# Key pieces in pairs and own columns in runs of eight and six

## The chip, the cores and the metric

The kernel runs on the 8 cores of one Trainium2 chip. Every core executes the same program on its own 64 of the 512 tokens; no core talks to another. The metric is the device time of the slowest core in microseconds.

## The reference

One decoder layer of width 2048 over 512 tokens. The input is normalised and projected once; the columns of the projection go to 4 GLA heads (key width 128, value width 256) and 8 HGRN2 heads (128 and 128). Each group runs a causal gated linear attention, its heads are normalised and gated, one output projection follows, the residual is added and the result is normalised.

```python
h = rmsnorm(x, norm_w[l])
proj = h @ w_in[l]
gq, gk, gv, gg, glr, hq, hf, hi, hg = jnp.split(proj, offsets, axis=-1)
log_a = log_sigmoid(glr @ gla_w_up[l] + gla_b_up[l]) / GLA_TAU
o_a = attention(gq, gk, gv, log_a);  o_a = head_rmsnorm(o_a) * silu(gg)
f = lb + (1.0 - lb) * sigmoid(hf)
o_b = attention(hq, 1.0 - f, hi, log(f));  o_b = head_rmsnorm(o_b) * silu(hg)
x = x + concatenate([o_a, o_b]) @ w_out[l]
return rmsnorm(x, final_norm_w)
```

## The kernel before

A core sees a window of the input: its own 64 tokens first, then the tokens before them, latest first. Weights arrive as one stream of pieces of 512 KB (`make_stream`, L65). SyncE asks for them in that order (L377), each into one of nine slots of a ring; a slot is asked for again when what was in it nine pieces earlier is done with (L366 to L375).

The kinds of pieces that matter here:

- `("C", FIRST, i)`: the first eight, the keys of the four GLA heads, alternating with slices of x.
- `("K", h, half)`: two pieces for each HGRN2 head h = 4 to 11. One holds half of the rows of the 128 columns of its gate input. ScalarE rounds it to the matmul's format (L697), VectorE takes the rest (L908); the two halves together are called the split. There are three split buffers. TensorE then does 24 matmuls of 128x512 into one bank (`key_blocks`, L414), after waiting for VectorE's half (L653).
- `("C", g, q)`: eight pieces for each of seven groups of own columns (queries, gates). They need no split; TensorE does four products a piece for the own 64 tokens alone (`own_product`, L449). After the eighth ScalarE copies the bank (`copy_own`, L751), TensorE transposes the copy (`turn`, L465), VectorE scales it (`own_columns`, L995), and a gate group has some steps more (L757 to L769, L1008 to L1021).
- `("H", i)`, `("V", g, i)`, `("O", b, half)`: slices of x, value weights and output weights of the stages after. The first `H` is asked for only when the last key piece is done (L368); it is split, too (L691, L904), and the first mix (`mix`, L545) waits for it.

For an HGRN2 head the chain behind its second key piece is: VectorE reads the bank (`head_keys`, L958), ScalarE three functions (L727 to L729), VectorE one step (L980), ScalarE two (L735, L736), VectorE two scans (L963, L964), ScalarE the decay (L749) and the key map (L743), VectorE the key product (L993). A GLA head has a like chain from its decay input (`decay_inputs`, L506; L719 to L721, L970, L972, the scans). When four heads are through, VectorE and ScalarE work out the pair terms (`pair_args` L1033, `pair_exp` L771, `pair_scale` L1046), TensorE the scores (L515), and both engines carry them over (`own_scores` L1064, `mixer_hi` L783, `mixer_lo` L1079).

The order on each engine is fixed when the program is written: position n is the n-th piece of the stream. `at(n, f, ...)` puts a step at a position, whole or broken. ScalarE and VectorE go through the positions; at each they do the split of its piece first, then the steps from n up to n + 1, sorted (L858, L1171). TensorE does the piece, then the steps set at exactly n (L647). `pos`, `turn_at` and `score_pos` give the positions; `k_at(h)` is that of head h's second key piece, `c_at(g)` that of group g's last own piece, `LAST_X` that of the last of the first eight weights. Before, a key piece comes after every third or fourth own piece.

Of the kernel before, what the change touches and what calls it, by code (L numbers as in the profile page):

```python
# [33 lines left out]
GLA_H, HG_H = 4, 8  # L34
# [23 lines left out]
OWN_GROUPS = len(C_GROUPS) - 1  # L58
# [6 lines left out]
def make_stream():  # L65


    cs = iter([("C", g, q) for g in range(OWN_GROUPS) for q in range(8)])
    take = lambda n: [next(cs) for _ in range(n)]
    s = []  # L70
    for i in range(8):
        s += [("x", i), ("C", FIRST, i)]
    for i in range(16):
        s += take((0, 4, 4)[i] if i < 3 else 3) + [("K", GLA_H + i // 2, i % 2)]
    s += list(cs)
    s += [("H", 0), ("H", 1)]
    for i in range(8):
        if i:
            s += [("H", i + 1)] if i < 7 else []
        s += [("V", 0, 2 * i), ("V", 0, 2 * i + 1)]  # L80
    os = iter([("O", b, half) for first, end in ((0, 8), (8, 12), (12, 16)) for half in range(2)
               for b in range(first, end)])
    for g, after in ((1, (0, 0, 0, 0, 0, 0, 4, 4)), (2, (0, 0, 2, 2, 2, 2, 2, 0))):
        for i in range(8):
            s += [("V", g, i)] + [next(os) for _ in range(after[i])]
    s += list(os)
    return s


STREAM = make_stream()  # L90
NS = len(STREAM)
AT = {p: n for n, p in enumerate(STREAM)}
# [6 lines left out]
def make_slots():  # L99
# [3 lines left out]
    for n in RING:  # L103
        if n == LATE:
# [15 lines left out]


LAST_X = AT[("C", FIRST, 7)]
GLA_POS = [dict(keys=3, z=6, scan=6, decay=8, scale=9), dict(keys=3, z=7, scan=8, decay=10, scale=11),
           dict(keys=3, z=9, scan=10, decay=12, scale=14), dict(keys=3, z=12, scan=13, decay=15, scale=17)]
HG_POS = dict(keys=4, log_sig=5, sig=6, log=8, scan=10, decay=11, hg_keys=11, scale=14)
LATE_POS = {4: dict(keys=7, log_sig=10, sig=11, log=13, scan=16, decay=17, hg_keys=22, scale=24),
            5: dict(log_sig=9, sig=10, log=12, scan=14, decay=15, hg_keys=16, scale=18),
            6: dict(keys=7, log_sig=8, sig=9, log=10, scan=12, decay=13, hg_keys=14, scale=16),
            8: dict(hg_keys=15, scale=17),
            10: dict(hg_keys=13, scale=16),  # L130
            11: dict(log_sig=7, sig=9, log=11, scan=14, decay=17, hg_keys=16, scale=18)}


def k_at(h):
    return AT[("K", h, 1)] if h >= GLA_H else LAST_X


def c_at(g):
    return AT[("C", g, 7)]


def turn_at(g):

    return c_at(g) + (3 if g in (1, 3) else 0)


def pos(h, what):
    if h < GLA_H:
        return LAST_X + GLA_POS[h][what]
    return k_at(h) + LATE_POS.get(h, HG_POS).get(what, HG_POS[what])  # L150


def cut(n):
# [27 lines left out]
def hymba_kernel(nc, xs, ws, lrx, wup2, par_d, xo, fn, out):  # L181
    with ExitStack() as ctx:
        place = {}

        def sb(name, shape, dt=F32):
            place[name] = -(-nc.sbuf_base // 32) * 32
            return ctx.enter_context(nc.sbuf_tensor(name, shape, dt))
# [11 lines left out]
        h = sb("h", [P, 2, KT, T], F32R)  # L199
# [6 lines left out]
        keys = sb("keys", [P, HEADS, T])  # L206
# [12 lines left out]
        gate = sb("gate", [P, 16, OWN])  # L219
# [91 lines left out]
        def v_last(g):  # L311
            return v_piece(g, KT // 2 - 1)
# [13 lines left out]
        def score_pos(g):  # L326

            if g == 0:
                n = LAST_X
                return dict(args=n + 18, exp=n + 19, scale=n + 22, scores=n + 26, own=n + 30, gap=1, step=1)  # L330
            if g == 1:
                n = pos(4 * g + 3, "scan")
                return dict(args=n, exp=n + 1, scale=n + 4, scores=n + 6, own=n + 9, gap=1, step=1)
            n = v_last(0)
            return dict(args=n - 12, exp=n - 10, scale=n - 7, scores=n + 1, own=n + 2.1, gap=0.5, step=2)

# [76 lines left out]
        def _(pe):  # L413
# [187 lines left out]
            def mean_square(g):  # L601
                _, ms = norm_banks(g)
                n = len(blocks_of(g)) // HEADS
                pe.wait_ge(sq_done, g + 1)
                parts = o_sq[:, 0:n * GC].rearrange("p (h e t) -> p h e t", h=HEADS, e=n)
                for e in range(n):
                    mm = pe.matmul(ms, ones[:, :], parts[:, :, e, :], start=(e == 0), stop=(e == n - 1))  # L607
                mm.then_inc(ms_ps, 1)
# [23 lines left out]
            def at(n, f, *a):  # L632
                todo.setdefault(n, []).append((f, a))

            at(LAST_X, sum_squares)
            at(LAST_X, low_rank)
            at(LAST_X + 3, rs_columns)
            at(LAST_X + 5, decay_inputs, range(3))
            at(pos(0, "scan") + 2, decay_inputs, range(3, 4))
            for g in range(OWN_GROUPS):  # L640
                at(turn_at(g) + 6, turn, g)
            for g in range(3):
                at(score_pos(g)["scores"], scores, g)
                at(o_pos(g)["turn"], turn_out, g)
                at(o_pos(g)["mean"], mean_square, g)
# [22 lines left out]
        def _(act):  # L668
            step = Steps(act, a_step)
# [142 lines left out]
            def out_rstd(g):  # L812
                _, ms = norm_banks(g)
                act.wait_ge(ms_ps, g + 1)
                if g:
                    act.wait_ge(mix_ok, g)
                step(act.activation(o_rs[:, :], ms, ACT.Ln, bias=cst[:, 0:1], scale=1.0 / (256 if g == 0 else 128)))
                act.activation(o_rs[:, :], o_rs[:, :], ACT.Exp, scale=-0.5).then_inc(o_rs_ok, 1)
# [6 lines left out]
            def at(n, f, *a):  # L825
                todo.setdefault(n, []).append((f, a))

            for i in range(8):
                at(AT[("C", FIRST, i)], square, i)
            at(LAST_X + 3, inverse_rms)  # L830
            at(LAST_X + 5, bounds)
            for h in range(GLA_H):
                at(pos(h, "z"), gla_log, h)
                at(pos(h, "decay"), decay, h)
# [4 lines left out]
                at(pos(h, "log_sig"), hg_log_sig, h)  # L839
            gates = [g for g, c in enumerate(C_GROUPS) if c[1] == "gate"]  # L840
            for g in range(OWN_GROUPS):
                at(c_at(g) + 6, copy_own, g)
                if g in gates:
                    at(turn_at(g) + 11, gate_log_sig, gates.index(g), g)
                    at(turn_at(g) + 12, gate_exp, gates.index(g))
            for g in range(3):
                for i in range(PARTS):
                    at(score_pos(g)["exp"] + i * score_pos(g)["step"], pair_exp, g, i)
                p = score_pos(g)
                at(p["own"] + (PARTS - 2) * p["gap"], mixer_hi, g, (2, 3))  # L850
                at(p["own"] + (PARTS + 1) * p["gap"], mixer_hi, g, (0, 1))
# [30 lines left out]
        def _(dve):  # L882
            step = Steps(dve, v_step)
# [111 lines left out]
            def own_columns(g):  # L995
                _, kind, to = C_GROUPS[g]
                t = turn_banks[g][:, 0:GC].rearrange("p (b t) -> p b t", t=OWN)
                rs = rs_bc[:, 0:OWN].rearrange("p (o t) -> p o t", o=1).to_broadcast([P, 4, OWN])
                dve.wait_ge(t_ps, g + 1)
                dst = q_t if kind == "q" else gx  # L1000
                if kind == "q" and to:
                    dve.wait_ge(score_ps, to)
                step(dve.scalar_tensor_tensor(out=dst[:, :].rearrange("p (b t) -> p b t", t=OWN), in0=t,
                                              scalar=SCALE if kind == "q" else 1.0, in1=rs, op0=ALU.mult,
                                              op1=ALU.mult))
                dve.sem_inc(t_read, 1)
# [126 lines left out]
            def at(n, f, *a):  # L1133
                todo.setdefault(n, []).append((f, a))
# [3 lines left out]
            for i in range(8):  # L1138
                at(AT[("C", FIRST, i)] + 1, add_squares, i)
            at(LAST_X, low_rank_weights)  # L1140
            at(LAST_X + 4, rs_columns)
            at(LAST_X + 14, bounds)
            for h in range(GLA_H):
                at(pos(h, "keys"), head_keys, h)
            for h in range(GLA_H):
                at(pos(h, "scale"), past_keys, h)
                at(pos(h, "scan"), gla_scan, h)
# [4 lines left out]
                at(pos(h, "keys"), head_keys, h)  # L1152
            gate_groups = [g for g, c in enumerate(C_GROUPS) if c[1] == "gate"]
            for g in range(OWN_GROUPS):
                at(turn_at(g) + 9, own_columns, g)
                if g in gate_groups:
                    at(turn_at(g) + 11, gate_log_sig, gate_groups.index(g))
                    at(turn_at(g) + 13, gates, gate_groups.index(g), g)
            for g in range(3):
                p = score_pos(g)  # L1160
                for i in range(PARTS):
# [88 lines left out]
```

## Time and profile before

| | |
|---|---|
| time, median of 3 runs | 382.55 us (382.41 to 382.58) |
| the profiled execution | 384.57 us, span 382.9 us on its slowest core (377.4 to 382.9) |
| granted TensorE clock, mean of the cores | 0.989 to 0.995 |
| TensorE busy | 358.2 us (94%) in 2458 matmuls |
| VectorE, ScalarE, GpSimd busy | 167.1, 129.7, 16.2 us |
| moved | 86.26 MB, 225 GB/s in the mean |

Times in rows are microseconds from the first instruction of core 3, the slowest. In the timelines, neighbouring like instructions are merged (x is their count), and the brackets say how long the engine was idle before and who ended that. In the chain of waits a row is a piece of the chain that ended last. Busy times of TensorE overlap, as matmuls are pipelined; distances between starts are the better measure.

### The profile page before, as it was taken

How to read it: one execution, taken by the hardware profiler on the slowest of the kernel's cores; microseconds unless marked ns; L12 is line 12 of the kernel's file. 1: busy time of each engine (PE TensorE's matmuls, PEld its weight loads, DVE VectorE, ACT ScalarE, POOL GpSimd, SP SyncE). 2: the span in 40 equal slices, each digit the busy share in tenths (PEclk: the TensorE clock that was granted, in tenths of full speed). 3: DMA queues.
4: the chain of work that ended last, by engine and by line, in shares of the span. 5: the costliest groups of instructions: out<-in, count | busy, mean ns of one | idle time of the engine just before them, and what ended most of it. 6: DMA issues, size and time to landing. Idle time of an engine off the chain costs nothing.

```text
span 382.9 us, 5944 instructions; the slowest of 8 cores (377.4 to 382.9 us)
## 1 busy us (share of the span) xinstructions
PE 358.2 (94%) x2458; PEld 269.6 (70%) x2458; DVE 167.1 (44%) x312; ACT 129.7 (34%) x201; POOL 16.2 (4%) x37
## 2 busy tenths in 40 slices
PE   0699998998999999999999999999997999999982
PEld 0588884666667976768877778778896976976631
DVE  2699522278682377570663534663133201201022
ACT  2885402076361477260464353430002001000022
POOL 7700000100000000000000000000000000000000
PEclk9999999999999999999999999999999899999997
DMA  6999710257677467675467699999999159778802
GB/s 180 309 340 336 251 55 2 92 198 261 219 226 239 196 184 248 227 227 214 142 251 266 223 297 320 315 342 337 322 299 244 55 152 323 241 262 253 288 24 55
DMA packets 24442, 86.26 MB, mean 225 GB/s; under 512 B 2912, under 2 KB 3040, under 8 KB 24416
## 3 DMA queue, kind: packets, MB, share of 16 engines
q1 hardware_dynamic: 24256, 85.63, 68.3%
q8 instruction: 19, 0.31, 0.3%
q10 hardware_dynamic: 160, 0.26, 0.3%
q14 instruction: 7, 0.06, 0.1%
HBM read 85.35 MB, written 0.52 MB: 224 GB/s over the span
## 4 chain that ended last, share of the span: by engine, by line
PE 90%; DVE 4%; DMA 3%; ACT 2%; issue 1%; SPq 0%; DVEq 0%
PE kb L420 22%; PE ab L561 19%; PE vb L580 8%; PE kb L618 7%; PE cb L461 7%; PE kb L439 6%; PE tb L461 6%; PE cb L439 3%; PE tb L439 3%; DMA raw<-ws 3%; PE ab L533 2%; PE vb L538 2%; PE ab L488 1%; PE kb L533 1%; PE tb L607 1%; DVE cum L964 1%
## 5 line engine op out<-in xcount | busy, mean ns | idle before, releaser
L420 PE MATMUL kb<-h,w_split 128*128 128x512 f32 x384 | 92.3, 396 | 2.2 <-DVE w_split L908 1.1
L420 PEld LDWEIGHTS kb<-h,w_split 128*128 128x128 f32 x384 | 70.9, 188 | 22.4 <-issue 5.9
L561 PE MATMUL ab<-mixer,r_hi 128*128 128x256 f32 x384 | 73.6, 292 | 0.2
L561 PEld LDWEIGHTS ab<-mixer,r_hi 128*128 128x128 f32 x384 | 60.6, 194 | 9.0 <-issue 5.2
L561 PE MATMUL ab<-mixer,r_lo 128*128 128x256 f32 x192 | 54.6, 284 | 0.0
L1100 DVE TENSOR_TENSOR mixed_in<-ab,par 128x512 f32<-128x512 f32 x24 | 16.6, 692 | 77.9 <-PE ab L561 77.9
L561 PEld LDWEIGHTS ab<-mixer,r_lo 128*128 128x128 f32 x192 | 37.2, 194 | 0.0
L439 PE MATMUL kb<-h,w_split 128*128 128x512 f32 x96 | 24.5, 403 | 12.5 <-ACT w_split L697 12.5
L908 DVE TENSOR_TENSOR w_split<-raw,w_split 128x1024 fp32r<-128x1024 f32 x24 | 29.4, 1224 | 9.7 <-ACT w_split L697 7.9
L580 PE MATMUL vb<-raw,mixed_in 128*64 128x128 f32 (+1 forms) x384 | 33.0, 314 | 0.0
L618 PE MATMUL kb<-raw,mixed 128*64 128x512 f32 x128 | 29.7, 595 | 1.0 <-DVE mixed L1119 1.0
L461 PE MATMUL cb<-raw,h_own 128*64 128x256 f32 x256 | 30.5, 383 | 0.0
L439 PEld LDWEIGHTS kb<-h,w_split 128*128 128x128 f32 x96 | 18.7, 196 | 16.5 <-ACT w_split L697 12.5
L697 ACT ACTIVATE w_split<-raw 128x1024 fp32r<-128x1024 f32 x24 | 25.2, 1050 | 15.0 <-PE tb L439 11.1
L580 PEld LDWEIGHTS vb<-raw,mixed_in 128*64 128x64 f32 x384 | 22.2, 136 | 7.1 <-issue 0.6
L461 PEld LDWEIGHTS cb<-raw,h_own 128*64 128x64 f32 x256 | 18.0, 137 | 10.5 <-issue 3.4
L803 ACT ACTIVATE o_out<-vb 128x256 f32<-128x256 f32 (+1 forms) x3 | 1.4, 455 | 70.3 <-PE vb L580 70.3
L461 PE MATMUL tb<-raw,h_own 128*64 128x256 f32 x192 | 23.0, 384 | 0.0
L461 PEld LDWEIGHTS tb<-raw,h_own 128*64 128x64 f32 x192 | 13.0, 137 | 8.4 <-issue 2.8
L618 PEld LDWEIGHTS kb<-raw,mixed 128*64 128x64 f32 x128 | 9.0, 137 | 13.5 <-issue 13.5
L894 DVE SCALAR_TENSOR_TENSOR h<-x_raw,par,h 128x512 fp32r<-128x512 f32 x16 | 11.5, 761 | 6.2 <-ACT h L680 6.2
L993 DVE TENSOR_TENSOR keys<-keys,cum 128x447 f32<-128x447 f32 x12 | 7.5, 622 | 14.5 <-ACT keys L743 13.4
(149 smaller groups left out, 351.8 us busy)
## 6 DMA issues: line engine op xcount, KB each, us to landing
raw<-ws SPq DMA_DIRECT2D x144, 512.0 KB, 6.3
x_raw<-xs SPq DMA_DIRECT2D x8, 512.0 KB, 14.0
raw<-xs SPq DMA_DIRECT2D x8, 512.0 KB, 14.4
x_res<-xo SPq DMA_DIRECT2D x2, 256.0 KB, 9.0
fnb<-fn SPq DMA_DIRECT2D x2, 256.0 KB, 9.5
wup<-wup SPq DMA_DIRECT2D x4, 64.0 KB, 11.3
out<-y_fin SPq DMA_DIRECT2D x2, 128.0 KB, 2.7
out<-y_fin ACTq DMA_DIRECT2D x2, 128.0 KB, 3.0
```

Of the source, the lines that this page charges most:

```text
L420: mm = pe.matmul(bank[:, :], a[:, s, cs], b[:, k, :], start=(k == 0 and j == 0), stop=(k == KT - 1 and j == 2))
L439: mm = pe.matmul(k_banks[h][:, :], a[:, s, c:c + P], b[:, k, :], start=(k == 0 and j == 0), stop=(k == KT - 1 and j == 2))
L461: mm = pe.matmul(c_banks[g % 2][rows, 0:256], h_own[:, k, :], raw[:, r, c:c + 256], start=(k == 0), stop=(k == KT - 1))
L533: pe.matmul(to[first:P, :], keys[:, h, j * P + first:(j + 1) * P], q_dec[:, h * OWN:(h + 1) * OWN], start=True, stop=True)
L538: pe.matmul(near[l // 4][0:OWN, c:c + OWN // 2], lk[:, l, h * OWN:(h + 1) * OWN], ex[:, l, 1, h * OWN // 2:(h + 1) * OWN // 2], start=True ...
L561: mm = pe.matmul(to, r[:, j, bs], mixer[:, g, j, a, :], start=(j == 0 and step == 0), stop=(j == JT - 1 and step == 2))
L580: mm = pe.matmul(v_banks[g][rows, low * width:(low + 1) * width], mixed_in[:, i % 2, e, h * OWN:(h + 1) * OWN], raw[:, r, at + h * width:a ...
L618: mm = pe.matmul(out_banks[half][rows, :], mixed[:, b, :], raw[:, r, s * 512:(s + 1) * 512], start=(b == 0), stop=(b == 15))
L697: act.activation(w_hi[:, w % SPL, :], raw[:, r, :], ACT.Copy).then_inc(hi_ok, 1)
L894: mm = dve.scalar_tensor_tensor(out=h_lo[:, k, :], in0=src, scalar=par[:, k:k + 1], in1=h_hi[:, k, :], op0=ALU.mult, op1=ALU.subtract)
L908: dve.tensor_tensor(w_lo[:, w % SPL, :], raw[:, r, :], w_hi[:, w % SPL, :], ALU.subtract).then_inc(lo_ok, 1)
L1100: dve.tensor_tensor(mixed_in[:, i % 2, :, :], ab[i % 2][:, :].rearrange("p (b c) -> p b c", b=2), nw, ALU.mult).then_inc(ah_ok, 1)
```

## The change

The stream puts both key pieces of a head next to each other, and behind them eight own pieces for heads 4 to 7 and six for heads 8 to 11. All positions of the stretch are set anew. The chain of head h now stands in the one position of head h+1's first key piece: behind that piece's split, ahead of the split of head h+1's second. The GLA heads' chains and the first copy of own columns stand in the position of K(5, 0); the splits of K(4, 1) and K(5, 0) come ahead of them. The pair terms of the GLA heads and head 4's chain come behind the split of K(5, 1). The pair terms of heads 4 to 7 stand in the position of K(8, 0), so ahead of K(8, 1)'s split. Transposes of own columns stand between a head's two key pieces on TensorE. The transposes of the row scales and the first three decay inputs come directly ahead of and behind K(4, 0). The last head keeps a position scheme of its own among the own pieces and the x slices. No instruction is added or removed.

```diff
-    for i in range(16):
-        s += take((0, 4, 4)[i] if i < 3 else 3) + [("K", GLA_H + i // 2, i % 2)]
-    s += list(cs)
+    for h in range(GLA_H, GLA_H + HG_H):
+        s += [("K", h, 0), ("K", h, 1)] + take(8 if h < 8 else 6)
...
+GLA_POS = [dict(z=0, scan=0.2, decay=0.4, scale=0.5), dict(z=0.1, scan=0.4, decay=0.55, scale=0.6),
+           dict(z=0.5, scan=0.55, decay=0.62, scale=0.66), dict(z=0.6, scan=0.64, decay=0.67, scale=0.68)]
+HG_POS = dict(keys=0, log_sig=0.1, sig=0.2, log=0.3, scan=0.4, decay=0.5, hg_keys=0.5, scale=0.6)
+LATE_POS = {4: dict(keys=1.1, log_sig=1.15, sig=1.2, log=1.3, scan=1.4, decay=1.5, hg_keys=10.55, scale=10.75),
+            5: dict(hg_keys=0.6, scale=0.8)}
+LAST_HEAD = dict(keys=3, log_sig=4, sig=6, log=8, scan=11, decay=14, hg_keys=13, scale=15)
...
 def turn_at(g):
-    return c_at(g) + (3 if g in (1, 3) else 0)
+    if g < OWN_GROUPS - 1:
+        return AT[("K", (5, 6, 7, 8, 10, 11)[g], 0)]
+    return c_at(g) + 6
 
 def pos(h, what):
     if h < GLA_H:
-        return LAST_X + GLA_POS[h][what]
-    return k_at(h) + LATE_POS.get(h, HG_POS).get(what, HG_POS[what])
+        return k_at(GLA_H + 1) - 1 + GLA_POS[h][what]
+    if h == GLA_H + HG_H - 1:
+        return k_at(h) + LAST_HEAD[what]
+    return k_at(h + 1) - 1 + LATE_POS.get(h, HG_POS).get(what, HG_POS[what])
 
+def own_pos(g):
+    if g == OWN_GROUPS - 1:
+        n = c_at(g)
+        return dict(copy=n + 6, read=n + 9, log=n + 11, exp=n + 12, gate=n + 13)
+    n = turn_at(g) + 1
+    if g == 0:
+        return dict(copy=n - 0.29, read=n + 0.05)
+    if g == 5:
+        return dict(copy=n + 1, read=n + 2)
+    return dict(copy=n + 1.5, read=n + 3, log=n + 3.5, exp=n + 4, gate=n + 4.5)
...
             if g == 0:
-                n = LAST_X
-                return dict(args=n + 18, exp=n + 19, scale=n + 22, scores=n + 26, own=n + 30, gap=1, step=1)
+                n = k_at(5)
+                return dict(args=n + 0.01, exp=n + 0.012, scale=n + 0.12, scores=n, own=k_at(6) - 0.1, gap=0.02, step=0.004)
             if g == 1:
-                n = pos(4 * g + 3, "scan")
-                return dict(args=n, exp=n + 1, scale=n + 4, scores=n + 6, own=n + 9, gap=1, step=1)
+                n = k_at(8)
+                return dict(args=n - 0.3, exp=n - 0.27, scale=n - 0.15, scores=n, own=k_at(9) - 0.3, gap=0.05, step=0.05)
...
-            at(LAST_X + 3, rs_columns)
-            at(LAST_X + 5, decay_inputs, range(3))
-            at(pos(0, "scan") + 2, decay_inputs, range(3, 4))
+            at(LAST_X, rs_columns)
+            at(LAST_X + 1, decay_inputs, range(3))
+            at(LAST_X + 2, decay_inputs, range(3, 4))
             for g in range(OWN_GROUPS):
-                at(turn_at(g) + 6, turn, g)
+                at(turn_at(g), turn, g)
```

ScalarE and VectorE take `own_pos` for the copy, the read and the gate steps in place of `c_at(g) + 6` and `turn_at(g) + 9` to `+ 13`. ScalarE's inverse roots and bounds move to `LAST_X + 2` and `+ 2.5`, VectorE's reads of the GLA keys, row scales and bounds to `LAST_X + 2`, `+ 2.5` and `+ 2.6`.

## Rows read from the trace of the kernel before

**Rows 1.** The page's part 4: shares of the chain that ended last.

```profile
PE 90%; DVE 4%; DMA 3%; ACT 2%; issue 1%; SPq 0%; DVEq 0%
```

**Rows 2.** Waits of TensorE: who for whom, us in total, times, longest.

```profile
PE kb L420 <- DVE w_split L908: 1.1, 1, 1.1
PE kb L420 <- DVEq L959: 1.1, 1, 1.1
```

**Rows 3.** Chain of waits in order of time: start us, us, what.

```profile
52.74 2.72 PE kb L439 x12
...
72.10 0.59 PE vb L503 x4
...
102.97 1.01 PE tb L461 x8
...
123.09 3.29 PE ab L533 x32
...
129.79 5.67 PE kb L420 x24
...
196.06 5.67 PE kb L420 x24
...
219.83 5.18 PE cb L461 x48
```

**Rows 4.** VectorE's timeline, 77 to 81 us: start us, us, instruction.

```profile
77.80 0.75 DVE L970 TENSOR_SCALAR t<-ab,par 128x512 f32<-128x512 f32 x1 [2.94 <-ACT z_abs L721]
...
80.85 0.75 DVE L970 TENSOR_SCALAR t<-vb,par 128x512 f32<-128x512 f32 x1
```

**Rows 5.** VectorE's timeline, 104 to 117 us.

```profile
104.40 0.42 DVE L1003 SCALAR_TENSOR_TENSOR q_t<-vb,rs_bc 128x256 f32<-128x256 f32 x1 [0.69 <-PE vb L480]
104.97 0.29 DVE L1041 TENSOR_TENSOR ex<-b_own 128x128 f32<-128x128 f32 x1
...
106.01 0.29 DVE L1041 TENSOR_TENSOR ex<-b_own 128x128 f32<-128x128 f32 x1
...
113.59 0.69 DVE L980 SCALAR_TENSOR_TENSOR logit<-logit,t 128x512 f32<-128x512 f32 x1
...
116.18 1.07 DVE L964 TENSOR_TENSOR_SCAN cum<-scan_ones,t 128x448 f32<-128x448 uint8 x1
```

**Rows 6.** VectorE's timeline, 164 to 190 us.

```profile
164.92 0.29 DVE L1057 TENSOR_TENSOR lk<-keys,ex 128x128 f32<-128x128 f32 x1 [0.22 <-ACT q_dec L779]
...
169.12 0.29 DVE L963 TENSOR_TENSOR_SCAN b_own<-scan_ones,t 128x64 f32<-128x64 uint8 x1 [0.21 <-DVE q_dec L1061]
...
187.57 1.56 DVE L1074 COPY_PREDICATED own_att<-masks,vb 64x128 f32<-64x128 uint8 x4 [0.21 <-DVE logit L958]
```

**Rows 7.** VectorE's timeline, 213 to 226 us.

```profile
218.85 0.69 DVE L958 TENSOR_TENSOR logit<-kb,rs_bc 128x512 f32<-128x512 f32 x1 [3.51 <-PE kb L420]
219.76 0.62 DVE L993 TENSOR_TENSOR keys<-keys,cum 128x447 f32<-128x447 f32 x1 [0.22 <-DVE logit L958]
221.71 0.69 DVE L980 SCALAR_TENSOR_TENSOR logit<-logit,t 128x512 f32<-128x512 f32 x1 [1.32 <-ACT t L729]
224.66 1.23 DVE L904 TENSOR_TENSOR r_lo<-raw,r_hi 128x1024 fp32r<-128x1024 f32 x1 [2.25 <-ACT r_hi L691]
```

**Rows 8.** ScalarE's timeline, 191 to 225 us.

```profile
191.47 1.05 ACT L697 ACTIVATE w_split<-raw 128x1024 fp32r<-128x1024 f32 x1
...
214.40 0.58 ACT L749 ACTIVATE cum<-cum 128x447 f32<-128x447 f32 x1 [1.07 <-DVEq L965]
...
223.57 1.06 ACT L691 ACTIVATE r_hi<-raw 128x1024 fp32r<-128x1024 f32 x1 [1.62 <-DMA raw<-xs]
```

**Rows 9.** Three windows: busy us and instructions by engine, PEclk, DMA share, GB/s.

```profile
20.00:40.00 20.00, 20.00 (x90) 16.58 (x89) 18.72 (x24) 13.92 (x18) 0.00 (x0) 1.00 1.01 340
293.30:296.40 3.10, 1.18 (x10) 0.79 (x7) 1.22 (x3) 0.60 (x1) 0.00 (x0) 1.00 0.77 272
296.40:299.50 3.10, 3.10 (x14) 2.83 (x13) 0.00 (x0) 0.89 (x2) 0.00 (x0) 0.50 0.03 9
```

More of the change, by code:

```diff
@@ L122 @@
 LAST_X = AT[("C", FIRST, 7)]
[L123 to L131, printed above, removed]
+GLA_POS = [dict(z=0, scan=0.2, decay=0.4, scale=0.5), dict(z=0.1, scan=0.4, decay=0.55, scale=0.6),
[4 more added lines that the diff above has]
+LAST_HEAD = dict(keys=3, log_sig=4, sig=6, log=8, scan=11, decay=14, hg_keys=13, scale=15)
 def k_at(h):
@@ L829, in _ @@
                 at(AT[("C", FIRST, i)], square, i)
-            at(LAST_X + 3, inverse_rms)
-            at(LAST_X + 5, bounds)
+            at(LAST_X + 2, inverse_rms)
+            at(LAST_X + 2.5, bounds)
             for h in range(GLA_H):
@@ L841, in _ @@
             for g in range(OWN_GROUPS):
-                at(c_at(g) + 6, copy_own, g)
+                at(own_pos(g)["copy"], copy_own, g)
                 if g in gates:
-                    at(turn_at(g) + 11, gate_log_sig, gates.index(g), g)
-                    at(turn_at(g) + 12, gate_exp, gates.index(g))
+                    at(own_pos(g)["log"], gate_log_sig, gates.index(g), g)
+                    at(own_pos(g)["exp"], gate_exp, gates.index(g))
             for g in range(3):
@@ L1140, in _ @@
             at(LAST_X, low_rank_weights)
-            at(LAST_X + 4, rs_columns)
-            at(LAST_X + 14, bounds)
             for h in range(GLA_H):
-                at(pos(h, "keys"), head_keys, h)
+                at(LAST_X + 2, head_keys, h)
+            at(LAST_X + 2.5, rs_columns)
+            at(LAST_X + 2.6, bounds)
             for h in range(GLA_H):
@@ L1154, in _ @@
             for g in range(OWN_GROUPS):
-                at(turn_at(g) + 9, own_columns, g)
+                at(own_pos(g)["read"], own_columns, g)
                 if g in gate_groups:
-                    at(turn_at(g) + 11, gate_log_sig, gate_groups.index(g))
-                    at(turn_at(g) + 13, gates, gate_groups.index(g), g)
+                    at(own_pos(g)["log"], gate_log_sig, gate_groups.index(g))
+                    at(own_pos(g)["gate"], gates, gate_groups.index(g), g)
             for g in range(3):
```

## The prediction

> **What bounds the kernel now.** I read the chain that ended last first: TensorE is nine tenths of it [rows 1], so the change is worth what it does to TensorE's queue of work. Next the waits of TensorE: between the first products and the first mix only two are left, one of 1.1 us on the vector engine's release of a key bank and one of 1.1 us on a second split [rows 2]. The chain in order of time prices pieces in their order [rows 3], VectorE's and ScalarE's timelines price the work that a key piece waits for [rows 4 to 8], and windows show the transfer rate and the clock [rows 9]. I write K4.0 and K4.1 for the two key pieces of head 4, and so on to head 11. "Own piece" is a piece of the own columns.
>
> **What is gained on TensorE.** 12 key matmuls in a steady run take 2.72 us, so a key piece of 24 takes 5.44; one behind own pieces takes 5.67 [rows 3]. A switch into keys costs 0.23. Six own pieces in a row take 5.18, or 0.863 each; the first behind a key piece takes 1.01 [rows 3], 0.15 more. Before, 16 key pieces stand alone; after, eight pairs do. Eight switches of 0.38 go: -3.0 us.
> The four transposes of the row scales (0.59, and 0.15 to start the own pieces again) now stand ahead of K4.0. There TensorE waits 1.1 us for the first key bank anyway [rows 2, 3], and that wait hides them: -0.75.
> The 1.1 us wait on a split is K5.0's. Its VectorE half stood behind three rounds of the GLA decays. After, it stands ahead of all of them, and K5.1's is next. The GLA inputs come right behind K4.0 rather than after four own pieces and the transposes, 4.3 us earlier (4 x 0.863, two starts, 0.59). A round lasts 3.05 us [rows 4]. From 77.8 - 4.3 = 73.5, four rounds, with decay and key steps of some 2.3 and K5.1's split of 2.3, end at 89.8; TensorE has eight own pieces and K5.0 still to do and arrives about 92. The wait goes: -1.1.
> Together -4.85. The own transpositions between two key pieces I count at nothing; they are there in both versions.
>
> **What is late instead.** ScalarE and VectorE take their steps in program order, so a split placed behind a chain waits for it. After, each K(h+1).1 is split behind the whole chain of head h, and TensorE needs it after 8 (later 6) own pieces and K(h+1).0. The plain chain, from the key read: 2.86 us to the second step of the gate [rows 7], 3.66 from there to the end of the scan [rows 5], decay about 0.65 with its handover [rows 8]: 7.2. Then 1.05 for ScalarE's half of the split [rows 8] and 1.23 for VectorE's, as the equal-sized slice shows [rows 7]: ready after 9.5. Behind six own pieces and a key piece TensorE comes after 5.33 + 5.67 = 11.0. K7.1, K10.1 and K11.1 are covered. Three places are not.
>
> *K6.1.* VectorE ends K5.1's split at 89.8. Then come three pair arguments of 1.04, own columns 0.57 [rows 5], keys of head 4 0.91 [rows 7], pair scaling about 3.0 (4.20 with a split of 1.2 in it [rows 6]): 97.4. Head 4's scan ends 3.66 later, decay and both halves of K6.0's split bring 103.9, and only then does VectorE read head 5's keys, though K5.1 was out at some 97.7. From 103.9: 6.52 to the scan, 0.65 decay, two key maps at 0.7 (estimate from the decay's 0.58) and 0.6 for a key product [rows 7, 8]: 113.0. Own scores and ScalarE's mixer steps: four copies, the diagonal and three mixer steps take 3.90 from 187.57 to the next split at 191.47 [rows 6, 8], two more copies 0.8: 117.6. Split 2.3: 119.8. TensorE: before, at 129.79 it has done one key piece and four own pieces more [rows 3]; 129.8 - 5.67 - 3.45 - 0.75 - 1.1 - 1.3 (seven starts of own runs, one key switch) = 117.5. A wait of 2.3, with the transposition ahead of K6.1 inside it, since its copy is behind the same split. Bounds: 1.0 if TensorE's and the chain's terms are each 0.6 off, 3.5 the other way.
>
> *K8.1.* All pair work of heads 4 to 7 stands ahead of its split. From head 7's key read: 7.2, key product 0.6, three arguments 3.1, three scalings 3.0, split 1.23: 15.2. TensorE comes 7.06 + 5.67 = 12.7 after K7.1, 12.9 with the transposition: late by 2.3 at least. And the key read is itself late. It stands behind K8.0's split on VectorE, and K8.0's bytes are the last of ten pieces (K7.1, eight own, K8.0) of which the first may be asked for only when the first own piece behind K6.1 is done, as the ring holds nine. A first piece lands 4.7 us after it is asked for (the slice asked for at K11.1's end, 218.85, is taken at 223.57 [rows 7, 8]); in a stretch with all queues full the core moves 340 GB/s [rows 9], 1.54 us for 512 KB. 1.0 + 4.7 + 9 x 1.54 = 19.6 behind K6.1, 21.9 when split; K7.1 ends at 7.06 + 5.67 + 5.45 + 0.2 = 18.4. So the chain starts 3.5 late and the wait is 5.8. Bounds: 2.3 (bytes in time) and 6.5.
> The Trainium skill (DMA: Bandwidth & Descriptors, Bandwidth) gives some 358 GB/s to each core when both cores of a pair stream; the row shows 340. By the page the ten pieces come 0.7 us sooner, and the sum would be 0.7 less.
>
> *The first mix.* The slice that it needs may be asked for only when K11.1 is done. It is rounded and split by 224.66 + 1.23 = 225.9, 7.05 behind K11.1's end at 218.85 [rows 7]. Before, nine own pieces (7.9) and a transposition cover that. After, six do: 0.15 + 6 x 0.863 = 5.33. A wait of 1.75. Bounds 1.2 (the transfer is shortened by idle queues) and 2.0.
>
> Two closer cases do not wait. The first scores want the pair work at 97.4, TensorE comes at 97.7. K9.1 is split behind the own scores of heads 4 to 7, which start when those scores end: 6.7 (129.79 - 123.09 [rows 3]), then key map, decay and key product 2.0, own scores with mixer steps 4.7, the last low halves 0.5 and the split 2.3: 16.2 behind K8.1, against 6.7 + 5.33 + 5.67 = 17.7.
>
> *The clock.* From 293.3 to 296.4 TensorE is busy 1.18 of 3.10 us; for the next 3.10 its clock is granted at 0.50, 1.2 GHz, which costs half of that stretch, 1.55 [rows 9]. The two waits of 1.1 us cost nothing of the kind: the price of a key piece behind them is the usual one. A wait of 5.8 is longer than what made it fall, so I charge 1.55 once, at K8.1. At K6.1 and the mix I charge none, with 3.1 as the other end.
> The Trainium skill (TensorE: Matmul & The Clock Gate, HAM oscillation — how this bites in real kernels) says that waits which cut dense matmul work apart can each be followed by cold matmuls, not just the first. By it the other two waits pay as well, and the time is that of the third rival below.
>
> **Sum.** -4.85 + 2.3 + 5.8 + 1.75 + 1.55 = +6.55 us. It is made against one execution of 384.57 us, a span of 382.9 with 1.7 around it; that is 2.0 above the median of 382.55. As a difference it carries over: 389.1, and I say 389.0. From the mix on, all steps stand as before relative to the mix, and their transfers keep a lead of over 1 us.
>
> **The rivals.**
> First, the same waits but small: K8.0's bytes land in time and the clock holds. -4.85 + 2.3 + 2.3 + 1.75 = +1.5: 384.1. For it: queues are idle before the ten pieces are asked for. Against: ten at 1.54 us leave no room.
> Second, faster. The batch's second split is simply in time, above all at K8.1, the longest chain; it decides once head 7's read to K8.1's split is under 12.9 us in place of 15.2, because steps I add up run beside each other. Then only the mix's wait is left: -4.85 + 1.75 = -3.1, 379.4. For it: every lone price is firm, and the two lost waits are real. Against: all pair steps are on one engine, and its rows already hold no idle time that could be squeezed.
> Third, the clock falls at all three waits: +6.55 + 3.1, 392.2. For it: [rows 9] show a fall after idle time that was broken by short work. Against: short waits without it.
> Fourth, gains and losses cancel, as when K8.1 waits 2.3 and K6.1 not at all with the mix near 1.2: 382 to 383.
> That a key piece behind its sister saves nothing is possible too: 3.0 dearer than each, but the first products' steady 2.72 speaks against it.
>
> **How the numbers follow.** Forecast 0.47, first rival 0.20, second 0.14, third 0.12, fourth 0.07. Under 0.2% (0.8 us) this kernel's runs can't tell a change from none. Faster 0.14 (second), same 0.07 (fourth), slower 0.79. The range of 382.5 to 392.5 leaves out the second and small parts of the third and fourth. The likeliest case alone spans 386.0 to 391.2 (K6.1 1.0 to 3.5, K8.1 4.0 to 6.5, the mix 1.75 to 2.0).
>
> **What would show it.** TensorE waits on a split of some 2 us in the pair of head 6 and of 5 to 6 in that of head 8, and on r_lo ahead of the first mix, with none at heads 7, 10 and 11; a granted clock of 0.50 behind head 8's wait; single key pieces at 5.44 behind their sister; VectorE reading head 7's keys well after K7.1's end, behind a ScalarE split that waits for a transfer. If those two waits are under 1 us, or the keys of head 7 are read at once, the forecast is wrong.

## The result, and the profile after

The changed kernel takes 393.63 and 394.55 us in its two undisturbed runs against 382.56 before, a ratio of 1.0291 with a 95% interval of 1.024 to 1.0343. In a later set of runs it came out the same: 393.67 and 394.63, ratio 1.0291 [1.0256, 1.0326]. So the change costs 11 us. I had said 389.0 with a range of 382.5 to 392.5: the direction was right, the size was not, and the time lies outside the range. (In some runs of every kernel, and in most runs of the paired versions below, one or more pairs of neighbouring cores, 0 and 1, 2 and 3 and so on, keep a granted clock of 0.81 for a long stretch that starts at about 107 us or later, and their key pieces take 6.6 us instead of 5.74; the readings below are of other cores unless they say so.)

What ended last, by engine, in the page of the changed kernel. It answers to [rows 1]:

```profile
PE 68%; DVE 12%; DMA 7%; ACT 7%; issue 3%; DVEq 0%; SPq 0%; ACTq 0%
```

TensorE's 90% has become 68%. VectorE, ScalarE and transfers now hold 26% of the chain where they held 9%: in some places TensorE is no longer the bound. TensorE's waits on the slowest core of the same run (who for whom, us in total, times, longest) answer to [rows 2]:

```profile
PE vb L494 <- ACT c_out L769: 6.7, 2, 5.5
PE ab L575 <- DVE r_lo L918: 2.1, 1, 2.1
PE kb L434 <- DVE w_split L922: 2.1, 2, 1.5
```

`vb L494` is the transposition of an own group, which stands between the two key pieces of a head, and `kb L434` is the key piece behind it. The same core's TensorE timeline (start us, us, instruction, idle time before it and its releaser) puts the waits in their places:

```profile
109.57 5.78 PE L434 MATMUL kb<-h,w_split 128*128 128x512 f32 x24
116.63 0.44 PE L494 MATMUL vb<-ident,c_out 128*128 128x128 f32 x2 [1.28 <-ACT c_out L769]
117.61 7.32 PE L434 MATMUL kb<-h,w_split 128*128 128x512 f32 x24 [0.55 <-DVE w_split L922]
...
150.36 5.73 PE L434 MATMUL kb<-h,w_split 128*128 128x512 f32 x24
161.55 0.69 PE L494 MATMUL vb<-ident,c_out 128*128 128x128 f32 x2 [5.46 <-ACT c_out L769]
163.75 8.28 PE L434 MATMUL kb<-h,w_split 128*128 128x512 f32 x24 [1.51 <-DVE w_split L922]
...
236.01 0.47 PE L575 MATMUL ab<-mixer,r_hi 128*128 128x256 f32 x2 [2.10 <-DVE r_lo L918]
```

These are K6.0 and K6.1, K8.0 and K8.1, and the first mix: the three places I had named. Where nothing waits, a key piece starts 5.72 us behind its sister, transposition included (K7.1 on this core). K6.1 starts 8.04 behind its sister, 2.3 late; K8.1 13.39 behind, 7.7 late. The chain of waits in order of time (start us, us, what) tells why K8.1 is late; [rows 3] are its counterpart:

```profile
135.44 10.76 DMA raw<-ws
146.23 1.06 ACT w_split L711
...
148.46 0.69 DVE logit L972
...
162.47 1.24 DVE w_split L922
163.75 8.28 PE kb L434 x24
...
228.61 4.92 DMA raw<-xs
233.55 1.06 ACT r_hi L705
234.63 1.24 DVE r_lo L918
236.01 7.47 PE ab L575 x48
```

ScalarE waits for K8.0's bytes, VectorE splits K8.0 and only then reads head 7's keys (L972), at 148.46, although K7.1 was out at 143.4. From that read to the end of K8.1's split pass 163.7 - 148.46 = 15.2 us, as I had added up. Last come windows of this core (busy us and instructions by engine, PEclk, DMA share, GB/s), which answer to [rows 9]:

```profile
114.50:118.00 3.50, 1.67 (x8) 0.92 (x7) 1.89 (x4) 2.06 (x4) 0.00 (x0) 1.00 0.90 270
118.00:125.00 7.00, 7.00 (x26) 5.39 (x26) 2.64 (x7) 2.82 (x5) 0.00 (x0) 0.76 0.65 244
154.00:160.70 6.70, 2.09 (x10) 1.39 (x8) 5.41 (x20) 3.48 (x7) 0.00 (x0) 0.87 0.93 363
160.70:164.10 3.40, 1.03 (x3) 0.64 (x4) 3.19 (x10) 0.80 (x2) 0.00 (x0) 0.50 0.07 28
164.10:171.00 6.90, 6.90 (x21) 5.39 (x21) 2.50 (x4) 2.70 (x5) 0.00 (x0) 0.63 0.25 78
236.00:239.00 3.00, 2.99 (x19) 3.00 (x20) 1.23 (x1) 1.83 (x3) 0.00 (x0) 0.74 1.00 311
```

The granted clock falls behind each wait, not behind one. K6.1 takes 7.32 instead of 5.72 (+1.6), K8.1 8.28 (+2.6), and the first mix 7.47 instead of 5.98 (+1.5).

### The profile page after: what moved, and what is told of

Same layout as the page of the kernel before. It is cut to its first block, busy times and chain, and to the rows that moved or that the text cites. A ratio compares the mean times of both kernels' runs of the same rounds, so it can differ in the third digit from the quotient of the medians.

```text
span 391.9 us, 5941 instructions; the slowest of 8 cores (382.3 to 391.9 us)
## 1 busy us (share of the span) xinstructions
PE 359.9 (92%) x2458; PEld 276.7 (71%) x2458; DVE 168.1 (43%) x312; ACT 131.3 (34%) x201; POOL 16.8 (4%) x37
## 4 chain that ended last, share of the span: by engine, by line
PE 68%; DVE 12%; DMA 7%; ACT 7%; issue 3%; DVEq 0%; SPq 0%; ACTq 0%
PE ab L575 19%; PE kb L434 12%; PE vb L594 8%; PE kb L632 7%; DMA raw<-ws 6%; PE kb L453 6%; PE tb L453 3%; PE cb L453 3%; PE cb L475 2%; DVE cum L978 2%; ACT w_split L711 2%; PE tb L475 2%; DVE w_split L922 1%; DMA raw<-xs 1%; PE ab L502 1%
## 5 line engine op out<-in xcount | busy, mean ns | idle before, releaser
L434 PE MATMUL kb<-h,w_split 128*128 128x512 f32 x384 | 95.8, 408 | 2.5 <-DVE w_split L922 2.1
L434 PEld LDWEIGHTS kb<-h,w_split 128*128 128x128 f32 x384 | 74.0, 196 | 22.0 <-issue 3.9
L453 PE MATMUL kb<-h,w_split 128*128 128x512 f32 x96 | 25.0, 410 | 10.3 <-ACT w_split L711 10.3
L453 PEld LDWEIGHTS kb<-h,w_split 128*128 128x128 f32 x96 | 19.1, 201 | 14.4 <-ACT w_split L711 10.3
L475 PE MATMUL cb<-raw,h_own 128*64 128x256 f32 x256 | 29.0, 381 | 0.0
L475 PEld LDWEIGHTS cb<-raw,h_own 128*64 128x64 f32 x256 | 19.2, 137 | 9.1 <-issue 1.8
L475 PE MATMUL tb<-raw,h_own 128*64 128x256 f32 x192 | 21.6, 380 | 0.0
L475 PEld LDWEIGHTS tb<-raw,h_own 128*64 128x64 f32 x192 | 15.3, 137 | 5.5 <-issue 0.7
L741 ACT ACTIVATE t<-logit 128x512 f32<-128x512 f32 x8 | 5.0, 630 | 25.4 <-DVEq L973 25.4
```

The lines of the kernel that those rows point to most:

```text
L434: mm = pe.matmul(bank[:, :], a[:, s, cs], b[:, k, :], start=(k == 0 and j == 0), stop=(k == KT - 1 and j == 2))
L453: mm = pe.matmul(k_banks[h][:, :], a[:, s, c:c + P], b[:, k, :], start=(k == 0 and j == 0), stop=(k == KT - 1 and j == 2))
L475: mm = pe.matmul(c_banks[g % 2][rows, 0:256], h_own[:, k, :], raw[:, r, c:c + 256], start=(k == 0), stop=(k == KT - 1))
L741: step(act.activation(t2[:, :], logit[h % 2][:, :], ACT.Abs))
```

## The experiments

**What to tell apart.** Theory: pairing itself gains, and three waits with a fall of the clock behind each cost it. Rivals: a wait is not what its place suggests (own group or pair work, ring depth or order), the clock falls for another reason than the idle time, and the pairs gain nothing. The remedies one by one and together, up to the version with a ring of ten, took 399.98 to 432.91 us as whole programs, so that every time which I expected of them was missed; what they tell is read from single cores.

### The changed kernel once more, core by core

> The changed kernel itself again, on the same chip as the three others. By the account of its waits: 393 to 395 where the cores hold their clock, with K8.0 to K8.1 of 11 to 14.5 us by core. Theory P: as many cores at 0.81 as in the paired version without waits (402 to 411). Theory D: fewer, as its waits break the work up.

Its undisturbed runs take 393.67 and 394.63, as expected. In the profile of the first the same terms can be read on all eight cores. "Read late" is the time from the end of K7.1 to VectorE's read of head 7's keys; "K8.1 late" is the distance of its start from K8.0's, less 5.72; the mix is taken to the start of the instruction behind it.

| core | read late | K8.1 late | difference | K6.1 us | K8.1 us | first mix us | span |
|---|---|---|---|---|---|---|---|
| 0 | 4.63 | 7.22 | 2.59 | 5.73 | 7.13 | 5.91 | 383.4 |
| 1 | 4.51 | 7.11 | 2.60 | 5.73 | 7.27 | 7.39 | 388.6 |
| 2 | 5.21 | 7.80 | 2.59 | 5.74 | 8.59 | 7.40 | 391.0 |
| 3 | 2.19 | 4.76 | 2.57 | 5.74 | 7.83 | 5.91 | 381.9 |
| 4 | 5.52 | 8.10 | 2.58 | 5.74 | 7.89 | 5.91 | 386.9 |
| 5 | 5.77 | 8.34 | 2.57 | 7.37 | 8.12 | 7.39 | 391.9 |
| 6 | 3.76 | 6.35 | 2.59 | 7.36 | 7.30 | 7.29 | 390.1 |
| 7 | 3.73 | 6.33 | 2.60 | 5.76 | 7.07 | 5.92 | 385.1 |

The core that ended last (core 5), TensorE and then VectorE in their timelines:

```profile
136.33 5.71 PE L434 MATMUL kb<-h,w_split 128*128 128x512 f32 x24
149.03 5.73 PE L434 MATMUL kb<-h,w_split 128*128 128x512 f32 x24
160.90 0.69 PE L494 MATMUL vb<-ident,c_out 128*128 128x128 f32 x2 [6.13 <-ACT c_out L769]
163.09 8.12 PE L434 MATMUL kb<-h,w_split 128*128 128x512 f32 x24 [1.51 <-DVE w_split L922]
```

```profile
146.66 1.22 DVE L922 TENSOR_TENSOR w_split<-raw,w_split 128x1024 fp32r<-128x1024 f32 x1 [9.63 <-ACT w_split L711]
147.81 0.68 DVE L972 TENSOR_TENSOR logit<-kb,rs_bc 128x512 f32<-128x512 f32 x1
```

The difference is 2.6 on every core: the chain in front of K8.1's split costs 2.6, and all the rest, 2.2 to 5.8 by core, is bytes of K8.0 that come late. From 128 to 140 us the cores moved 283, 283, 284, 297, 298, 307, 308 and 326 GB/s, with queues busy for 0.89 to 1.02 of the time. I had reckoned with 340, from 20 to 40 us of the kernel before.

### The pair work behind the split

```diff
-  copy=n + 1.5                                        (own groups 1 to 4)
+  copy=n + 0.005
...
-  args=n - 0.3, exp=n - 0.27, scale=n - 0.15, ... step=0.05      (pair work of heads 4 to 7)
+  args=n + 0.01, exp=n + 0.012, scale=n + 0.12, ... step=0.004
```

> The pair steps of heads 4 to 7 (arguments, exponentials, scalings) and the copy of own group 3 move behind the split of K8.1; nothing else. Theory A (the split of K8.1 waits behind the pair steps in the order of ScalarE and VectorE): the wait ahead of K8.1 falls from 5.2 to 8.4 us, by core, to between 0 and 2.5 us (what is left is the late landing of K8.0's bytes), K8.1 takes 5.5 to 6 us where it took 7.4 to 8.6, the scores behind it do not wait; the slowest core ends 6 to 9 us earlier, 385 to 388 us. Theory B (the late bytes of K8.0 alone make the wait): the chain still starts late, the wait stays above 4 us, time within 2 us of the changed kernel. Theory C (pairs make TensorE slower by themselves, its clock falling under denser work whatever the waits): K8.1 keeps its 7.4 to 8.6 us.

On the four cores that can be read (0, 1, 4, 5) K8.1 is late by 1.0, 1.1, 2.5 and 2.4 instead of 5.3 to 8.6, and takes 5.77, 5.73, 7.35 and 7.33. On the last two it did not come down to the 5.5 to 6 that I expected: behind a wait of 2.4 the clock still falls. TensorE's timeline on core 0:

```profile
147.00 5.73 PE L434 MATMUL kb<-h,w_split 128*128 128x512 f32 x24
152.76 0.44 PE L494 MATMUL vb<-ident,c_out 128*128 128x128 f32 x2
153.75 5.78 PE L434 MATMUL kb<-h,w_split 128*128 128x512 f32 x24 [0.56 <-DVE w_split L922]
```

Head 7's keys are read 4.3 late here as well, and yet K8.1 comes nearly in time: late bytes cost only through the chain that starts with them. The work reappears further on: the scores, which I expected not to wait, now wait 1.1 for VectorE's read of own group 3, and K9.1 1.4 on this core.

### Own scores behind the split

```diff
-  own=k_at(6) - 0.1      (group 0)
+  own=k_at(6) + 0.01
```
(with the same early copy of the own groups)

> The own scores and mixer steps of the GLA heads and the copies of own groups 1 to 4 move behind the second split of their pair; the pair steps of heads 4 to 7 stay ahead of K8.1's. Theory A: the wait ahead of K6.1 falls from 2.3 us to under 0.7 us and K6.1 takes 5.7 us on every core (on five of eight it took 7.3); the slowest core gains 2 to 4 us, 389 to 392. Theory C: K6.1 keeps 7.3 us on about half of the cores though the wait is gone.

On cores 4 and 5 K6.1 starts 6.04 and 6.10 behind its sister and takes 5.72 and 5.73; the wait and the clock behind it are both gone. K8.1 stays late, by 8.1 and 5.4. The early copy is in this version and in the one before it, where K6.1 stayed 2.3 late, so the two part the causes: the 2.3 at K6.1 is the own scores and mixer steps in front of its split, and K8.1's wait is the pair work in front of its own.

### A ring of ten

```diff
-RAW, SPL = 9, 3
+RAW, SPL = 10, 3
```
(two small buffers laid over others to make room)

> One size changed: the ring of weight slots is ten deep rather than nine (two small tensors share room with dead ones for it). K7.1 and with it the nine pieces behind may be asked for when K6.1 is split, not after the first own piece behind K6.1. Theory A with late bytes as a part: head 7's keys are read within 0.3 us of K7.1's end (5.2 late on the slowest core), the wait ahead of K8.1 falls to 2.3 to 2.6 us on all cores alike, and the slowest core gains 3 to 5.5 us, 388 to 391. Theory B (late bytes are all of it): the wait ahead of K8.1 goes wholly and the gain is over 6 us. If transfers are not late, nothing moves.

K8.1 is still late, by 6.6 on core 4 and 4.4 on core 5. That missed what I expected. In rows of core 4, first a window and then TensorE's timeline:

```profile
122.00:126.00 4.00, 4.00 (x29) 2.76 (x29) 1.78 (x3) 1.39 (x2) 0.00 (x0) 1.00 0.22 87
```

```profile
149.40 5.73 PE L434 MATMUL kb<-h,w_split 128*128 128x512 f32 x24
159.52 0.69 PE L494 MATMUL vb<-ident,c_out 128*128 128x128 f32 x2 [4.39 <-ACT c_out L769]
161.72 7.50 PE L434 MATMUL kb<-h,w_split 128*128 128x512 f32 x24 [1.51 <-DVE w_split L922]
```

One more buffer doesn't close the hole of 87 GB/s from 122 to 126. K7.1's piece is now asked for at 118.17, when K6.1 is split, but not the nine behind it, as I had thought: an own piece still waits for an own piece of the run before, the first until 125.03. From there nine requests go out within 6.4 us, as fast as TensorE frees the slots, and their pieces land 1.7 us apart. So the tenth buffer takes one piece out of the batch and leaves the batch. The keys are read 4.0 and 1.8 late, and the 2.6 of the table appears again (6.6 - 4.0, 4.4 - 1.8).

### TensorE kept busy in the waits

```diff
+at(turn_at(g), fill, {1: 4, 3: 12}.get(g, 0))     # products whose result nobody reads
+fill(3, tb)                                       # ahead of the first mix
```

> Work is added that the result does not use: products of two constant tiles, 0.43 us each, 4 ahead of the transposition in the pair of head 6, 12 in that of head 8, 3 ahead of the first mix, some 8.2 us in all, placed where TensorE waits. Theory A with the clock as a price of idle time: the starts of K6.1, K8.1 and the mix stay where they are within 0.8 us, K6.1 takes 5.7 us on all cores, K8.1 under 6.5 and the first mix 5.9 on all, and the slowest core ends 3 to 6 us earlier than the changed kernel, 387 to 391, although it does more. Theory C (the clock falls under dense work): the three stretches keep their times or grow, and the kernel is no faster than the changed one, 393 or more.

TensorE's timeline on core 2, K6 and K8:

```profile
111.60 5.78 PE L434 MATMUL kb<-h,w_split 128*128 128x512 f32 x24
117.22 1.89 PE L618 MATMUL cb<-rs_bc,ones 128*128 128x256 f32 x8
...
119.67 5.76 PE L434 MATMUL kb<-h,w_split 128*128 128x512 f32 x24 [0.34 <-DVE w_split L929]
...
150.85 5.73 PE L434 MATMUL kb<-h,w_split 128*128 128x512 f32 x24
156.42 5.34 PE L618 MATMUL cb<-rs_bc,ones 128*128 128x256 f32 x24
...
163.51 5.78 PE L434 MATMUL kb<-h,w_split 128*128 128x512 f32 x24 [1.53 <-DVE w_split L929]
```

The waits stay as long as they were; the pieces behind them are back at full speed. On cores 0 to 3 K6.1 takes 5.74 to 5.78, K8.1 5.73 to 5.78 on three of the four (7.09 on core 1), and the mix, taken as in the table, 5.9 to 6.0. The dear pieces were the clock, and the clock followed the idle time.

### Eight own pieces ahead of the mix

```diff
-take(8 if h < 8 else 6)
+take({8: 6, 9: 5, 10: 5}.get(h, 8))     # and the last head's steps two places later
```

> One size changed: heads 9 and 10 have five own pieces behind them rather than six, head 11 eight rather than six, and the last head's late steps keep their place relative to the slices of x. Theory A (the first slice of x may be asked for only at K11.1's end and takes 5.8 to 7.1 us to be split, against 5.33 us of own pieces): with 7.06 us of own pieces the wait ahead of the first mix, 0.4 to 2.3 us by core, falls under 0.5 on all, and the first mix takes 5.9 us on all undisturbed cores, where two of eight took 7.4. K10.1 and K11.1, with 10.1 us ahead of them and ready after 9.5, wait under 0.5. Rival (the wait is for late values or mixer steps): it stays.

In its one run key pieces take 6.6 us on all eight cores. There TensorE no longer waits for r_lo ahead of the first mix, where cores at the same clock wait up to 2.0 with six own pieces (the first version below), and K10 and K11 don't wait with five own pieces before them. With 5.74 a piece (the repeat below) the wait is 0 to 0.7 instead of 0.4 to 2.9. So most of the mix's wait was the missing cover; what is left on four cores of the repeat isn't explained.

### The three remedies together

> Both moves at once (pair steps behind K8.1's split, own scores behind K6.1's, copies ahead), and the read of own group 3 ahead of the pair steps, since the scores waited 1.1 us for it in the kernel with the first move alone. Theory A: from the start of K4.0 to the first mix an undisturbed core takes 159 to 163 us (162.65 before, 167.3 to 173.1 in the changed kernel), with K6.1's and K8.1's waits under 0.7 and 2.5 us and no scores wait; what is left is late bytes and the mix. Theory C (pairs as such are slow): 166 or more.

> The two moves with the last head's eight own pieces. Theory A: from K4.0 to the first mix 158 to 162 us on an undisturbed core; 1 to 4 us faster than the kernel before where neither is disturbed, 378.5 to 381.5. If late bytes are what bounds a pair of cores now, the later core of a pair stays near 162 and the time near 382.

> The same with the ring ten deep. If late bytes are what is left, the later core of a pair gains some 1 us more, 377.5 to 381; the ring still has to wait for one own piece of the batch before, so K8.0's bytes may stay up to 2 us late. If late bytes do not matter any more, the same time as with nine.

> The paired version without the three waits once more, beside the one with the pairs taken apart, on the same chip. Theory P: most cores at 0.81 again, key pieces of 6.58, 401 to 404 us. Theory D, if it is the chip: a good part of the runs at 377 to 380 with key pieces of 5.45 to 5.75.

The first holds the first two remedies, the second all three, the third a ring of ten besides, and the last is the second once more. On the cores that can be read K6.1 and K8.1 are late by 0.5 at most, and with eight own pieces at the end the wait for r_lo is 0.7 at most. The first three have medians of 403.67, 401.73 and 401.88. In the repeat one run of five takes 382.61, beside 382.72 for the kernel before; the others take 398.63 to 399.94, for the reason named with the result. The profile is of the run of 382.61. Waits of TensorE on its core 0:

```profile
PE ab L547 <- issue: 1.1, 1, 1.1
...
PE kb L434 <- DVE w_split L922: 0.8, 2, 0.6
...
PE vb L494 <- ACT c_out L769: 0.4, 1, 0.4
```

From K4.0 to the first mix it takes 160.5 to 161.3 on six cores and 164 on two, against 162.65 before. Two other waits have come: K7.1 is 1.3 to 1.7 late (2.7 and 3.5 on the two cores, with the clock behind it), and the scores wait 1.1 to 1.3 (`ab L547` above). So with the three waits the time goes that I ascribe to them, but the pairs then win nothing over the kernel before.

### Key pieces apart again

```diff
-s += [K(h,0), K(h,1)] + own
+s += [K(h,0)] + own[:half] + [K(h,1)] + own[half:]     # the chains stay where they were; head 11 stays a pair
```

> The version without the three waits (late own chain and pair steps, eight own pieces at the end), but with half of the own pieces of each head between its two key pieces (heads 4 to 10; head 11 stays a pair). Same work, same chains in front of the splits. Theory P (11 us of key matmuls in one piece bring the clock of 0.81): key pieces of 5.45 to 5.70 on all cores and K4.0 to the first mix of 157 to 161. Theory D (it is the work without idle time, paired or not, or the chip): key pieces of 6.5 to 6.6 from about 108 us on most cores again, as in the paired version without waits.

It takes 395.16 in its undisturbed run and 411.31 to 412.29 in the other three. This edit brought a wait of its own, on the fourth GLA input (TensorE, core 0):

```profile
78.03 2.04 PE L528 MATMUL ab<-lr_t,wup 128*128 128x512 f32 x2 [8.14 <-DVEq L989]
```

The stage takes 172.8 there, far from my 157 to 161. The input waits for VectorE's step on the first one, which stands behind K5.0's split; K5.0's bytes are now asked for only when the first own piece is done, at 69.93, and land at 73.25. The run answers another question, though: head 7's keys are read 0.04 behind K7.1 on all eight cores. With own pieces between the key pieces, and so without the batch of ten, K8.0's bytes come in time. On the clock it tells less. Its key pieces take 5.73 to 5.78 on all cores, but so do most of those of the paired version in the profile beside it: the two don't tell the theories on the granted clock apart. What brings the lower clock stays open.

### The start of the change alone

```diff
-at(LAST_X + 3, rs_columns); at(LAST_X + 5, decay_inputs, range(3))
+at(LAST_X, rs_columns);     at(LAST_X + 1, decay_inputs, range(3))
```

> The kernel before with one part of the change alone: the four transposes of the row scales ahead of K4.0, and the GLA inputs directly behind it; the stream of pieces is the old one. If the terms of my sum hold, -0.75 (the transposes lie in the wait for the first key bank) and -1.1 (no wait at K5.0): 380.7 against 382.55. Rival: what TensorE gains here is waited for at a later piece (the first scores or K5.1, whose split then stands behind the chain as K5.0's did): 382.0 to 382.6.

(VectorE's `rs_columns` goes from `LAST_X + 4` to `LAST_X + 3.5` with it.) Its undisturbed runs have a median of 380.85 against 382.72, a difference of -1.87 where I had -1.85; the ratio is 0.9938 [0.9915, 0.9961]. Waits of TensorE on core 0:

```profile
PE ab L561 <- DVEq L1006: 0.7, 1, 0.7
PE kb L420 <- DVEq L959: 0.5, 1, 0.5
```

The wait on K5.0's split [rows 2] is gone, the one for the first key bank is 0.5 instead of 1.1, and one has come: ahead of the first mix TensorE waits for VectorE's read of the last own group, 0.7 here and 0 to 1.3 over the cores. Where it doesn't wait, K4.0 to the mix takes 160.7, -1.95. On the core that ended last (core 5) it is 161.2, -1.4, and the fall of the clock around 296 us [rows 9] is missing, worth 1.5. That the runs agree so closely with my sum is in part luck. This is the version that beats both kernels.

## Why the prediction was wrong

On the core that ended last (core 0 of the first profile), K4.0 to the first mix takes 173.1 instead of 162.65, and the mix 1.5 more: +11.95 where I had +6.55, so that 5.4 are missing. (That this is near the 11 us of the runs is in part luck. From the mix on, this core takes 155.9 and the slowest core of before 155.7, as that one has the fall of [rows 9], 1.5 us as well, and this one doesn't; and K4.0 starts 1.65 earlier here.) Term by term:

- **Gain.** Taking all waits and clock losses off, cores 0 and 5 of the repeat both leave 156.8 to 156.9: -5.8, predicted -4.85. The start part is -1.95 of it (predicted -1.85). Pairing gives -3.85, not -3.0, but not by steady pairs: that of head 10 saves 0.33 instead of 0.38 (from K10.0 to K11.0 16.71 us, and 17.04 with the pieces apart in the kernel that has only the new start), 2.6 for eight. Where the other 1.2 lie was not traced.
- **K6.1.** Predicted 2.3, measured 2.33 to 2.39 on all cores of both profiles, by the mechanism named.
- **K8.1, the chain.** Predicted 2.3 with the bytes in time, measured 2.6 on every core. Right but for 0.3.
- **K8.1, the late bytes.** Predicted 3.5; measured 5.1 on core 0 and 2.2 to 6.0 over the cores of both profiles. The mechanism was right and the size off, by 1.6: I took 340 GB/s from [rows 9], and this stage gives less. On core 0 the ten pieces are asked for from 125.99, 1.05 behind K6.1's end, to 135.44. The first lands after 4.85 us (I had 4.7), and the nine behind it take 15.4 instead of 13.9: 1.71 each, which is 307 GB/s. The Trainium skill (DMA: Bandwidth & Descriptors, Bandwidth) gives some 358 GB/s to each core when both cores of a pair stream. Over the 12 us read in the repeat no core comes up to it, the highest with 326, and the 0.7 us that I had weighed goes the other way.
- **The first mix.** Predicted 1.75 within 1.2 to 2.0; measured 2.1 to 2.3 on four cores and 0.4 to 0.6 on the others, and 0.4 to 2.9 in the repeat. The place was right, a single value for all cores was not.
- **The clock, the step that failed.** I charged 1.55 once. Measured on core 0: 1.6 + 2.55 + 1.5 = 5.65, which is 4.1 of the 5.4 us that are missing. I had argued that waits of 1.1 us cost nothing and therefore charged nothing at waits of 2. But a wait of 2.3 with a transposition in it did cost 1.6 at K6.1, on five cores of eight in the first profile and two in the repeat, and at K8.1 the charge was 1.4 to 2.9 on all of them. That was my third rival, which priced each fall at 1.55, and it had too small a chance. The rule of the Trainium skill (TensorE: Matmul & The Clock Gate, HAM oscillation — how this bites in real kernels), that each wait can be followed by cold matmuls, agrees with the windows above: 0.76, 0.63 and 0.74 behind the three.
- **One core for eight.** I summed one core. The time is that of the slowest of eight, and both the late bytes and the falls of the clock strike each core differently: in the repeat the spans range over 10.0 us, from 381.9 to 391.9, and in the profile of before over 5.5, from 377.4 to 382.9. The slowest core is the one on which several come together. A range should have been made for that core, with its upper end above the third rival's 392.2.

What I had said doesn't wait (K7.1, K9.1, K10.1, K11.1, the first scores) didn't, but for 0.8 us at most (K7.1 on one core of the repeat).

## What to carry to other kernels

Price a new wait on TensorE as the wait and a fall of its clock behind it, above all when the slowest of several cores counts; a row that shows a wait without a fall shows one core in one run. Filler products could buy the second part back here, but not the first. When a batch of transfers grows as large as its ring, take the rate from a batch of that kind, and sum for the slowest core. Test a change's parts alone: here the lines at its start hold a gain of 0.6% which its main part buried.

## What the hardware did that I had not expected

- In the same 12 us of one run the eight cores moved 283 to 326 GB/s with their queues busy for 0.89 to 1.02 of the time, against 329 to 349 from 20 to 40 us of that run.
- A fall of the clock behind a wait is no fixed price. With the same wait of 2.3 us on all eight cores it struck K6.1 on five in one run and on two in another. Between 285 and 307 us TensorE has the same two waits, of 1.2 and 0.7 us, in the kernel before, the changed one and the one with the new start alone; the granted clock falls to 0.50 behind them [rows 9] on seven cores of eight in the profile of the first, and stays at 1.00 on all eight in the first profile of the second and in that of the third.
- Filling the idle time took the price away: with products in the wait, K6.1 took 5.74 to 5.78 on four cores, and K8.1 5.73 to 5.78 on three of them instead of 7.1 to 8.6.
